# Feed-forward as seven products of quarter blocks in place of the plain products

**Profiler page.** One profiled execution on the slowest core, in us unless ns is written; L12 is line 12 of the kernel. 1 busy time (PEld: TensorE's weight loads), 2 busy tenths in 40 slices (PEclk: granted clock), 3 DMA queues, 4 the chain that ended last, 5 costly groups with the idle time before them and its releaser, 6 DMA issues.

```text
span 1998.3 us, 33893 instructions
## 1 busy us (share of the span) xinstructions
PE 1814.7 (91%) x13839; PEld 1515.6 (76%) x13839; DVE 823.0 (41%) x1320; ACT 613.1 (31%) x1421; POOL 394.1 (20%) x606
## 2 busy tenths in 40 slices
PE   5999999999766798698887996999999999999996
PEld 5999899844435575488873446999999999999995
DVE  7211111265337673833421544444444444333336
ACT  3111111365446554523221213222222222222223
POOL 4500021388244655310010001000000000000004
PEclk9999999999786655699968997999999999999998
DMA  6211121200551011000004101111111111111102
GB/s 157 62 45 33 43 93 56 82 8 1 151 166 34 27 29 36 1 3 2 2 1 159 42 16 53 43 42 42 51 54 42 42 42 42 51 54 42 42 21 89
DMA packets 103829, 100.07 MB, mean 50 GB/s; under 512 B 15522, under 2 KB 89906, under 8 KB 103714
## 3 DMA queue, kind: packets, MB, share of 16 engines
q1 hardware_dynamic: 91266, 81.15, 13.7%
q0 software_dynamic: 6720, 17.11, 2.9%
q10 hardware_dynamic: 5728, 0.19, 0.2%
HBM read 85.78 MB, written 12.65 MB: 49 GB/s over the span
## 4 chain that ended last, share of the span: by engine, by line
PE 52%; DVE 3%; ACT 1%; issue 1%; DMA 0%; POOLq 0%; POOL 0%; DVEq 0%; SPq 0%; ACTq 0%
PE ps L431 12%; PE ps L433 12%; PE ps L432 12%; PE ps L2460 6%; PE ps L2101 1%; PE ps L2122 1%; PE ps L2118 1%; PE ps L2025 1%; DVE arena L2634 1%; PE ps L2552 1%; PE ps L2553 1%; PE ps L2174 0%; DVE arena L2211 0%; PE ps L2172 0%; DVE h_split L2495 0%
## 5 line engine op out<-in xcount | busy, mean ns | idle before, releaser
L431 PE MATMUL ps<-h_split,w_split 128*128 128x384 f32 (+1 forms) x768 | 251.4, 327 | 3.4 <-DVE w_split L2615 3.4
L433 PE MATMUL ps<-h_split,w_split 128*128 128x384 f32 (+1 forms) x768 | 251.3, 327 | 0.0
L432 PE MATMUL ps<-h_split,w_split 128*128 128x384 f32 (+1 forms) x768 | 251.1, 327 | 0.0
L2645 DVE TENSOR_TENSOR arena<-arena,ps 128x1024 f32<-128x1024 f32 x144 | 175.5, 1219 | 148.9 <-PE ps L433 140.0
L433 PE MATMUL ps<-w_split,u_split 128*128 128x512 f32 x512 | 199.4, 389 | 0.0
L432 PE MATMUL ps<-w_split,u_split 128*128 128x512 f32 x512 | 199.3, 389 | 0.0
L431 PE MATMUL ps<-w_split,u_split 128*128 128x512 f32 x512 | 199.2, 389 | 0.0
L2675 POOL TENSOR_TENSOR arena<-arena 128x1024 f32<-128x1024 f32 (+1 forms) x9 | 22.3, 2481 | 760.8 <-DVE arena L2634 760.8
L2623 DVE TENSOR_TENSOR u_split<-above_u_split,u_split 128x384 fp32r<-128x384 f32 (+1 forms) x96 | 49.3, 514 | 296.7 <-ACT above_u_split L2596 296.6
L2575 ACT ACTIVATE w_split<-below_w_split 128x1024 fp32r<-128x1024 f32 x64 | 64.1, 1049 | 325.1 <-PE ps L433 307.5
L431 PEld LDWEIGHTS ps<-h_split,w_split 128*128 128x128 f32 x768 | 145.0, 189 | 4.2 <-issue 3.6
(11 more groups left out here) (389 smaller groups left out, 3611.5 us busy)
## 6 DMA issues: line engine op xcount, KB each, us to landing
below_w_split<-in_w_up SPq DMA_DIRECT2D x32, 512.0 KB, 4.8
below_w_split<-in_w_down SPq DMA_DIRECT2D x32, 512.0 KB, 3.9
w_raw<-in_w_in SPq DMA_DIRECT2D x27, 512.0 KB, 3.8
arena<-in_x_prompt SPq DMA_DIRECT2D x16, 512.0 KB, 3.8
arena<-in_cache_sb_k SPq DMA_DIRECT2D x64, 128.0 KB, 2.7
arena<-in_cache_sb_v POOLq DMA_DIRECT2D x64, 128.0 KB, 2.9
nat_scratch<-nat_stage POOLq DMA_DIRECT2D x32, 128.0 KB, 2.0
arena<-nat_scratch SPq DMA_DIRECT2D x16, 256.0 KB, 2.8
```

The lines of the kernel that those rows point to most:

```text
L431: pe.matmul(out, w_hi, x_hi, start=first, stop=False)
L432: pe.matmul(out, w_hi, x_lo, start=False, stop=False)
L433: return pe.matmul(out, w_lo, x_hi, start=False, stop=last)
L2645: dve.tensor_tensor(y, y, p, ALU.add).then_inc(S("dn_out"), 1)
```

**Timings so far.**

| | before |
|---|---|
| time, median of 3 runs | 1998.08 us (1996.21 to 2002.1) |
| profiled execution, its own time | 1999.91 us |
| span of the profile | 1998.3 us |
| TensorE matmul busy | 1814.7 us, 91% |
| VectorE busy | 823.0 us, 41% |
| ScalarE busy | 613.1 us, 31% |
| GpSimd busy | 394.1 us, 20% |
| bytes moved by DMA | 100.07 MB, mean 50 GB/s |

**Reference program.**

```python
x = x + _rms(jnp.einsum('btc,cd->btd', mix, P['w_out']), P['norm_mix_post'])
h2 = _rms(x, P['norm_ffn_pre'])
u = jnp.square(jax.nn.relu(jnp.einsum('btd,df->btf', h2, P['w_up'])))
x = x + _rms(jnp.einsum('btf,fd->btd', u, P['w_down']), P['norm_ffn_post'])
```

**Change tried.** For the 1024 prompt tokens both projections are computed by a scheme of seven products of quarter blocks instead of eight: the two operands of each matrix product are cut in two by two blocks, sums and differences of blocks are made, split in high and low, and multiplied, and the results are put together by further sums. The weight's sums (S1 to S4) are made on VectorE from each chunk's raw weights; the tokens' sums (T1 to T4) once, at the end of the output projection. The up projection goes over 16 chunks of two times 128 features (one of each half of the feed-forward width), and three partial results are copied out of PSUM by ScalarE while the same bank goes on accumulating. The sums of u that the down projection needs are made in the up phase, and seven blocks of u per chunk are stored to DRAM. The down projection runs after the whole up projection, as 112 steps over DRAM-fed units with four operand slots (NDF), and sums over all features in PSUM; VectorE and ScalarE put the corners together. The 64 samples take the plain products: stationary, with 256 columns of the weight moving in the up projection and 512 in the down projection. x1 is stored to DRAM after the output projection and read back for the residual, which VectorE adds.

The core of the diff (lines removed are those of the functions above; the token tiles' combination during the output projection, the waits, the loads and the placing of buffers are left out):

```diff
...
+        B11, B12, B21, B22 = range(4)
...
+        T1, T2, T3, T4, T_B22, T_B21, T_B11 = range(7)
+        S2, S1, S3, A11, A12, A21, A22, S4 = range(8)
...
+        SLOTS = [F0 + 5 * 4096 + 2048 * n for n in range(4)] + [RAW0, SF]
+        NIN = len(SLOTS)
+        NDF = 4
+        NQF = 4
...
+        x1_dram = nc.dram_tensor("x1_scratch", [TOK, D], F32, kind="Internal").ap()
+        u_dram = nc.dram_tensor("u_scratch", [7, NCH, P, 512], F32, kind="Internal").ap()
...
+        UP_ORDER = (("P1", "P2", "P5", "P6", "P7", "P4", "P3", "smp", "fold"),
+                    ("P1", "P2", "P6", "P5", "P7", "smp", "P4", "fold", "P3"))
...
+        def sum_form(dve, step, c, form):
+            up_loaded(dve, c)
+            form_free(dve, c, form)
+            t = sf_sum(form)
+            a11, a12, a21, a22 = (up_block(c, f) for f in (A11, A12, A21, A22))
+            if form == S1:
+                ins = dve.tensor_tensor(t, a21, a22, ALU.add)
+            elif form == S2:
+                step(dve.tensor_tensor(t, a21, a22, ALU.add))
+                ins = dve.tensor_tensor(t, t, a11, ALU.subtract)
+            elif form == S3:
+                ins = dve.tensor_tensor(t, a11, a21, ALU.subtract)
+            else:
+                step(dve.tensor_tensor(t, a12, a22, ALU.subtract))
+                step(dve.tensor_tensor(t, t, a21, ALU.subtract))
+                ins = dve.tensor_tensor(t, t, a11, ALU.add)
+            ins.then_inc(S("up_sum"), 1)
+        def high_form(act, c, form):
+            if form in SUMS:
+                act.wait_ge(*upto("up_sum", 4 * c + SUMS.index(form) + 1))
+                src = sf_sum(form)
+            else:
+                up_loaded(act, c)
+                form_free(act, c, form)
+                src = up_block(c, form)
+            act.activation(form_part(form, 0), src, ACT.Copy).then_inc(S("up_hi"), 1)
+        def low_form(dve, c, form):
+            dve.wait_ge(*upto("up_hi", 8 * c + form + 1))
+            src = sf_sum(form) if form in SUMS else up_block(c, form)
+            dve.tensor_tensor(form_part(form, 1), src, form_part(form, 0).bitcast(F32), ALU.subtract)\
+                .then_inc(S("up_lo"), 1)
...
+                if i == 3:
+                    for form in SUMS:
+                        sum_form(dve, step, 0, form)
+                if i == 4:
+                    for form in range(8):
+                        low_form(dve, 0, form)
...
+        T_RAW = {T1: B11, T3: B12, T4: B21, T_B22: B22}
+        T_FORMS = (T1, T2, T3, T4, T_B22)
+        def token_high(act, form):
+            act.wait_ge(*upto("m_o", NT))
+            act.wait_ge(*upto("t_sum", 5 if form == T2 else 4))
+            src = fm_sum(T2) if form == T2 else h_raw(T_RAW[form])
+            act.activation(fm[form][0][:, :, :], src, ACT.Copy).then_inc(S("t_hi"), 1)
+        def token_low(dve, form):
+            dve.wait_ge(*upto("t_hi", T_FORMS.index(form) + 1))
+            src = fm_sum(T2) if form == T2 else h_raw(T_RAW[form])
+            dve.tensor_tensor(fm[form][1][:, :, :], src, fm[form][0][:, :, :].bitcast(F32), ALU.subtract)\
+                .then_inc(S("t_lo"), 1)
...
+            def product(c, bank, weight, tokens, first):
+                for k in range(4):
+                    out = ps[:, bank, :]
+                    w_hi, w_lo = (form_part(weight, y)[:, k, :] for y in range(2))
+                    x_hi, x_lo = fm[tokens][0][:, k, :], fm[tokens][1][:, k, :]
+                    pe.matmul(out, w_hi, x_hi, start=(first and k == 0), stop=False, skip_group_check=True)
+                    pe.matmul(out, w_hi, x_lo, start=False, stop=False, skip_group_check=True)
+                    ins = pe.matmul(out, w_lo, x_hi, start=False, stop=(k == 3), skip_group_check=True)
+                ins.then_inc(S("up_ps"), 1)
...
+                    both = hs[:, k, :, :].rearrange("p y t -> p (y t)")
+                    for y in range(2):
+                        ins = pe.matmul(out, both, af[y][:, k // 4::2, k % 4, :], start=(k == 0 and y == 0),
+                                        stop=(k == KD - 1 and y == 1), skip_group_check=True)
...
+                    if name == "P1":
+                        pe.wait_ge(*upto("up_lo", 8 * c + A11 + 1))
+                        if c >= 2:
+                            pe.wait_ge(*upto("up_c21", c - 1))
+                        elif c == 0:
+                            pe.wait_ge(*upto("m_x1", NT - 1))
+                        else:
+                            pe.wait_ge(*upto("m_x1", NT))
+                        product(c, bank["X"], A11, T_B11, True)
+                    elif name == "P2":
+                        pe.wait_ge(*upto("up_lo", 8 * c + A12 + 1))
+                        if c >= 2:
+                            pe.wait_ge(*upto("up_c", c_done(c - 2, "C11")))
+                        product(c, bank["Y"], A12, T_B21, True)
+                    elif name == "P6":
+                        pe.wait_ge(*upto("up_snap", 3 * c + 1))
+                        if c == 0:
+                            pe.wait_ge(*upto("t_lo", 2))
+                        product(c, bank["X"], S2, T2, False)
+                    elif name == "P5":
...
+                        product(c, bank["Z"], S1, T1, True)
+                    elif name == "P7":
...
+                        product(c, bank["X"], S3, T3, False)
...
+                    elif name == "P4":
...
+                        product(c, bank["X"], A22, T4, False)
+                    else:
+                        pe.wait_ge(*upto("up_lo", 8 * c + S4 + 1))
...
+                        product(c, bank["Z"], S4, T_B22, False)
...
+            a11, a21, a12, a22 = (u_block(c, n) for n in ("C11", "C12", "C21", "C22"))
+            dve.tensor_tensor(u_part(c, U_D6), a21, a11, ALU.subtract).then_inc(*did("dve"))
+            dve.tensor_tensor(u_part(c, U_D7), a12, a22, ALU.subtract).then_inc(*did("dve"))
+            dve.tensor_tensor(u_part(c, U_S1), a11, a22, ALU.add).then_inc(*did("dve"))
+            dve.wait_ge(*so_far("dve"))
+            dve.tensor_tensor(a21, a21, a22, ALU.add).then_inc(S("u_form"), 1)
+            dve.tensor_tensor(a12, a12, a11, ALU.add).then_inc(S("u_form"), 1)
...
+            for c in range(1, NCH):
+                more = c + 1 < NCH
+                squared(c - 1, "C12")
+                sample_u(c - 1)
+                take(c, 0, "P1")
+                high_form(act, c, S4)
+                squared(c, "C11")
+                take(c, 1, "P6")
+                if more:
+                    high_form(act, c + 1, S2)
+                    high_form(act, c + 1, S1)
+                take(c, 2, "P7")
+                squared(c, "C22")
+                if more:
+                    high_form(act, c + 1, S3)
+                sample_half(c)
+                if more:
+                    for form in (A11, A12, A21):
+                        high_form(act, c + 1, form)
+                else:
+                    down_high(act, 0)
+                squared(c, "C21")
+                if more:
+                    high_form(act, c + 1, A22)
+                else:
+                    down_high(act, 1)
+            squared(NCH - 1, "C12")
+            sample_u(NCH - 1)
...
+            def corner(c, name):
+                n, bank, after = {"C11": (0, "Y", "P2"), "C22": (2, "Z", "P7"), "C12": (1, "Z", "P3")}[name]
+                dve.wait_ge(*upto("up_ps", up_done(c, after)))
+                dve.wait_ge(*upto("up_snap", 3 * c + n + 1))
+                stage_free(dve, c)
+                dve.tensor_tensor(u_block(c, name), ps[:, up_banks(c)[bank], :], snap[:, n, :], ALU.add)\
+                    .then_inc(S("up_c"), 1)
...
+            for c in range(1, NCH):
+                more = c + 1 < NCH
+                corner(c - 1, "C12")
+                sum_form(dve, step, c, S4)
+                low_form(dve, c, S4)
+                u_forms(dve, step, c - 1)
+                corner(c, "C11")
+                if more:
+                    sum_form(dve, step, c + 1, S2)
+                    sum_form(dve, step, c + 1, S1)
+                    low_form(dve, c + 1, S2)
+                corner(c, "C22")
+                if more:
+                    sum_form(dve, step, c + 1, S3)
+                    for form in (S1, S3, A11, A12, A21, A22):
+                        low_form(dve, c + 1, form)
+                else:
+                    down_sum(dve, 1)
+                    down_low(dve, 0)
+                    down_low(dve, 1)
+            corner(NCH - 1, "C12")
+            u_forms(dve, step, NCH - 1)
...
+        def up_sync(sp):
+            def store(c):
+                sp.wait_ge(*upto("u_form", 2 * c + 2))
+                for n in range(7):
+                    sp.dma_start(u_dram[n, c], u_part(c, n)).then_inc(S(f"u_out{c % 2}"), 16)
+            sp.wait_ge(*upto("t_lo", 5))
+            load_up(sp, 2)
+            for c in range(1, NCH):
+                store(c - 1)
+                if c + 2 < NCH:
```

(144 more changed lines are left out.)

800 lines of the change are left out of this document (550 added, 250 removed).

**After the run.** Run time went down by 4.3%.

The changed kernel takes 1910.67 us (median of 4 runs, 1908.5 to 1913.65) against 1997.14 us of the kernel before (median of 4 runs, 1994.01 to 2002.1). The ratio is 0.9566, with a 95% interval of 0.9542 to 0.959. The profiled execution has a span of 1908.4 us against 1998.3 us.

What follows compares the result with a forecast made beforehand. TensorE's streamed columns were taken to bound the feed-forward. From 1998 us, savings of 76, 14 and 16 us gave 1892 us; new stalls of 8 and 4 us made 1904 us, range 1882 to 1938 us.

Steps and rivals of the forecast that it cites:

- gap ahead of the first feed-forward matmul: Before the feed-forward, 20 us pass in VectorE's work on the last tiles; two products would now be ready to run.
- first matmuls and chunks, waits and half clock: Feed-forward start: late samples and the next chunk's eight low parts give some of 20 us back, leaving 14 us saved.
- matmuls of the feed-forward at a steady pace: Both projections: 1,507,328 columns at 0.441 ns take 665 us, plus about 3 us for small folds; 76 us less.
- up chunks, chain of ScalarE and VectorE: Up projection: engines waiting for each other in turn lose 0.5 us per chunk, 8 us.
- down projection, stalls: Down projection: steps with corners need about as much VectorE as TensorE time (3.2 us); 4 us lost.
- end, after the last matmul: Kernel end: four half-finished tiles, the samples and a store take some 18 us instead of 34 us, 16 us less.
- The folds: Feed-forward: the small folds were to add about 3 us in all to TensorE's 665 us of columns.
- The strongest case for a slower kernel: Up projection: chain stretches all 16 chunks from 21.2 to 28 us, losing 109 us, ending about 2001 us; slower 0.04.
- Loads: Down projection: loads ask for up to 250 GB/s, against 362 GB/s reached before, so they should hide.

**Why the prediction was right, and where its terms were off.**

The forecast was 1904 us in a range of 1882 to 1938 us; 1910.67 us was measured, 86.5 us less than the kernel before. The main cause of the gain is the one it named: TensorE bounds the feed-forward, and the change streams 1,507,328 columns there in place of 1,687,552. This was shown by putting an eighth product's matmuls back in both projections and nothing else: 1994.66 us, a ratio of 0.9981 (0.9956 to 1.0005) to the kernel before, so the whole gain was gone.

Of the 89.9 us between the two profiled spans, 3.4 us were gained before the feed-forward and lie within the spread of unchanged code: the first up matmul came anywhere from 1196.2 to 1205.1 us in kernels that are the same up to there. The other 86.5 us are these:

| part | forecast | in the two traces |
|---|---|---|
| gap ahead of the first feed-forward matmul | 20 us, most of it gone | 20.4 us less (20.9 to 0.5) |
| first matmuls and chunks, waits and half clock | part of the 20 us given back; with the gap 14 us less | about 3 to 8.9 us, 6 us more |
| matmuls of the feed-forward at a steady pace | 744 to 668 us | about 756 to 677.2 us, 79 us less |
| up chunks, chain of ScalarE and VectorE | 8 us more | none |
| down projection, stalls | 4 us more | 10.5 us more |
| end, after the last matmul | 34 to 18 us | 34.3 to 17.4 us along the chain; 19.1 to 15.6 us, 3.5 us less, after TensorE's last product |

- The start was right, for the reason given: two products stand ready when the output projection ends, and the gap and the first chunks together gave 14.5 us, where 14 us were counted.
- The forecast took 744.0 us, to the last matmul on the chain of waits at 1963.96 us, as the time of all columns, and so 0.441 ns per column. In fact TensorE's products went on to 1979.2 us in the kernel before, beside VectorE's last tiles: 759.2 us in all, 0.450 ns per column. The last 34,304 columns were counted in the 744 us, and again the 15.2 us in which they ran were counted in the 34 us behind them. So the saving at the end was the term most off: 16 us forecast, 3.5 us measured once TensorE's work is counted to its end. The end did shrink for the reason given, that the tiles are half finished when the last product is done.
- The changed kernel's matmuls take 677.2 us at a steady pace, not 668 us. Counting columns alone was not enough: a matmul of 512 columns starts every 0.2267 us (0.443 ns per column), but one of the samples' 256 columns every 0.119 us (0.467 ns). The folds take 0.36 us per chunk, 5.8 us in all, where 3 us were counted. The kernel before had narrow matmuls of its own (384 columns every 0.174 us, 320 every 0.147 us), so the saving still came out near the forecast: 79 against 76 us.
- The chain between ScalarE, VectorE and TensorE was expected to cost half a microsecond in each up chunk. It costs nothing: from 1240 to 1554 us TensorE is busy all the time at the full clock. With 11 of 12 matmuls of one product left out the chunk only shrank from 21.47 to 20.28 us, and TensorE waited for a ScalarE copy in each. So that chain takes 20.3 us a round and has 1.2 us to spare. The strongest case for a slower kernel (the chain stretching a chunk to 28 us) was far off.
- The down projection's stalls were expected in the steps where VectorE has as much to do as TensorE. They cost 10.5 us, not 4 us, and nearly all of it at two borders. At the first steps VectorE is still at the last up chunk's sums of u (3.6 us from one matmul to the next; read from the timeline). At the first step of M6, the second of the three last products, a bank is freed by ScalarE copies that stand behind a high part (2.9 us). With eight of VectorE's sums taken away in the steps ahead of M6 this gap was as long as before; with three operand slots, and the copies one step earlier, it fell to 0.5 us, and most of it came back later, at sample operands. That kernel took 1910.51 us, as long as with four slots.
- Loads were expected to hide. The trace shows no wait of TensorE for a load in the down projection: up to 395 GB/s were moved, and M6 and the product behind it, M7, ran at 256 GB/s with TensorE busy for 94.97 of 95 us. At the first two steps ScalarE and VectorE did wait 2.2 and 3.8 us for blocks of u, under the last up matmuls; whether that has a part in the first gap was not tested.
- What the forecast took for granted was worth as much as the gain. With the samples moving in the up projection (48 matmuls of 64 columns per chunk) the kernel took 2011.85 us, no faster than the kernel before (ratio 1.0032, 0.9991 to 1.0074). In the kernel before they were moving too, but as 64 of 320 columns of a matmul that ran anyhow. Once the prompt's columns go through sums that the samples have no part in, the samples need matmuls of their own, and the shape of these decides.

The errors partly cancel. The forecast's gain of 94 us was 12.5 us too high for the end and 6.5 us too high for the down projection's stalls, but 8 us too low for a chain that cost nothing and 3 us too low for the matmuls. That the time came within 7 us of the forecast is in part luck. The sizes in the table are read from the two traces, and no kernel has only one of these parts.

**What to carry to other kernels.**

Where TensorE streams without a gap, price a change by its columns, and then look at every matmul that isn't 512 columns wide: a matmul with weights of its own cost at least 0.11 us here. Take the end of TensorE's work from its own timeline and not from the chain of waits, which can leave the engine while it still has matmuls to do. A scheme that saves products pays only as long as the chain of copies and sums beside it stays shorter than the matmuls of a round; leave one product out to learn how much room there is. Stalls sat at the borders between phases, where one engine's queue still holds the old phase's work. Look there for copies that free a bank but stand behind work that waits; here, moving them took the gap away, with no gain in time.

**What the runs showed of the hardware.**

- The granted clock fell from 1.00 to 0.50 while TensorE had no gap at all: it did so in a row of 48 matmuls of 64 columns that started every 0.111 us, in 12 of the last 14 chunks before the row was over, and it cost about 52 us in all. With 32 matmuls of 128 columns at the same spacing it stayed at 1.00. That row is shorter, so columns and length are not fully separated; but with 64 columns the clock fell after 26 to 30 matmuls in four of those chunks. The Trainium skill ("TensorE: Matmul & The Clock Gate", section "What's actually happening") ties the clock to how busy TensorE has been. The traces show that a stream of matmuls of 64 columns without an idle moment did not keep it up.
- Matmuls on high and low parts, each with its own weight load, started every 0.2267 us at 512 columns, 0.174 us at 384, 0.147 us at 320, 0.119 us at 256, and 0.11 us at 128 and at 64, all at the full clock. From 256 to 512 columns that is about 13 ns each on top of one column per cycle of 2.4 GHz (512 columns: 213.3 ns).
- At half the clock the same matmuls started every 0.21 us at 64 columns and every 0.43 us at 512.
- DMA moved 395 GB/s in 8 us in which stores of u and loads for the down projection ran together.
